# Eight of twenty projection groups computed between the attention's tiles, and values of two heads in one bank

## The edit

Twelve groups (k, v, q0, xb0 to xb2) are left before attention. The eight others (q1, q2, q3, xb3) are computed between attention's tiles, in bank 6, with weights of their own place (in the memory of the recurrence's output, not yet in use) and a transfer of their own; one group is spread over the tiles around each change of turn. VectorE rotates each late q, or copies the late xb, between its output steps of two turns. The value product is written to one bank with both heads (64 partitions each), and the sums with a ones matrix to another: four matmuls of 64 columns instead of two of 128. In layer 1 x is parked without the affine, and ScalarE applies it after the reload, in the merge and at the start of the output projection. The columns of ones in the value tiles, and their fills, go.

```diff
-WIN_CHUNKS = ["kA", "v", "q0", "q1", "q2", "q3", "xb0", "xb1", "xb2", "xb3",
+WIN_CHUNKS = ["kA", "v", "q0", "xb0", "xb1", "xb2", "q1", "q2", "q3", "xb3",
...
+    X_AT = (8, 9, 10, 11, 13, 15)
...
+    LATE = [(n, th) for n in WIN_CHUNKS[6:10] for th in range(2)]
+    LATE_AT = {}
+    for g_, n_th in enumerate(LATE):
+        turn_ = 9 * (g_ - 1) + LAG
+        steps = [(6 * g_ + k, 2) for k in range(4)] if g_ < 2 else [(turn_ - 3, 2), (turn_ - 2, 2), (turn_, 4)]
+        k0 = 0
+        for at, n_ in steps:
+            LATE_AT.setdefault(at, []).append(n_th + (k0, k0 + n_))
+            k0 += n_
...
+    def pe_late(pe, l, cname, th, k0, k1):
+        off = (WIN_CHUNKS.index(cname) - 6) * 128
+        group = ("win", l, cname, th)
+        pe.wait_ge(wlate_in, l)
+        if k0 == 0:
+            pe_bank(pe, group, 6)
+        for kc in range(k0, k1):
+            pe.wait_ge(h_dve if l == 0 and kc >= H_ACT else h_ok, (l, 0, kc, th))
+            ins = pe.matmul(PG(group), wlate[:, kc, off:off + 128], hT[:, kc, tsl(th)], start=(kc == 0), stop=(kc == 7))
+        if k1 == 8:
+            ins.then_inc(grp, group)
...
-        for e_ in range(2):
-            group = ("O", l, c, th, e_)
+        vv = (cvb if kind == "ctx" else vb)[:, kb, g * 64:(g + 1) * 64]
+        for i, lhs in enumerate((vv, onesb[:, 0:64])):
+            group = ("O", l, c, th, i)
             if ti == 0:
-                pe_bank(pe, group, 4 + (2 * (c * 2 + th) + e_) % 3)
-            vv = cvaug[:, g * 2 + e_, kb, :] if kind == "ctx" else vaug[:, g * 2 + e_, kb, :]
-            ins = pe.matmul(PG(group)[:, q0:q1], vv, pt[gi % NPT][:, e_, 0:q1 - q0], start=(ti == 0), stop=(ti == ntl - 1))
-            ins.then_inc(pv_done, (l, gi, e_))
+                pe_bank(pe, group, 4 + i)
+            for e_ in range(2):
+                ins = pe.matmul(PG(group)[64 * e_:64 * e_ + 64, q0:q1], lhs, pt[gi % NPT][:, e_, 0:q1 - q0],
+                                start=(ti == 0), stop=(ti == ntl - 1))
+            ins.then_inc(pv_done, (l, gi, i))
...
         for n in range(8):
+            if tag == "1" and n < 2:
+                act_x_in(act, l, 6 + n)
             act_squares(act, l, tag, kind, 0, n)
...
+    def act_x_in(act, l, n):
+        if l > 0:
+            act.wait_ge(x_in[n], l)
+            act.activation(xT[:, n, :], xT[:, n, :], AF.Identity, bias=V(l - 1, "l2b", n, 1), scale=V(l - 1, "l2g", n, 1)).then_inc(x_ok, (l, n))
...
+            if it in X_AT:
+                act_x_in(act, l, X_AT.index(it))
...
-        if l > 0:
-            for c in range(8):
-                dve.wait_ge(h_ok, (l, 0, c, 1))
-                dve.tensor_scalar(xT[:, c, :], xT[:, c, :], V(l - 1, "l2g", c, 1), ALU.mult, V(l - 1, "l2b", c, 1),
-                                  ALU.add).then_inc(x_ok, (l, c))
+        for g in range(2):
+            dve_late(dve, l, *LATE[g])
...
+                for i in range(2):
+                    group = ("O", l, c, th, i)
+                    dve.wait_ge(pv_done, (l, gi, i))
+                    if i == 0:
+                        dve.tensor_copy(ob, PG(group)).then_inc(by_dve, group)
+                    else:
+                        dve.tensor_scalar(rd, PG(group), esink[:, l, c:c + 1], ALU.add).then_inc(by_dve, group)
+                if c * 2 + th + 2 < len(LATE):
+                    dve_late(dve, l, *LATE[c * 2 + th + 2])
                 dve.wait_ge(by_dve, ("O", l, c, th, 1))
+                dve.reciprocal(rd, rd).then_inc(rd_ok, (l, c, th))
```

More of the change, by code:

```diff
@@ L33 @@
                ("cb", 4), ("clg", 4), ("clb", 4), ("bm", 24), ("l1g", 8), ("l1b", 8), ("fcw", 132),
-               ("fcb", 44), ("l2g", 8), ("l2b", 8), ("sink", 8)]:
+               ("fcb", 44), ("l2g", 8), ("l2b", 8), ("sink", 4)]:
     _VOFF[_n] = _o
@@ L65, in weight_tiles @@
             names += [(("mod", 0, j), 8, 512) for j in range(4)]
-        names += [(("win", l, j), 8, WIN_TILES[j][1]) for j in range(3)]
+        names += [(("win", l, j), 8, WIN_TILES[j][1]) for j in range(2)]
         names += [(("mod", l, j), 8, 512) for j in range(4, 12)]
@@ L89 @@
         WEIGHT_ELEMS += 128 * NFF * 128
+LATE_OFF = WEIGHT_ELEMS
+WEIGHT_ELEMS += 128 * 8 * 512
 class Sig:
@@ L262, in build_program @@
     lrudg = sb("lrudg", [128, 16, 128], BF16)
-    esink = sb("esink", [128, DEPTH, 8], F32)
+    esink = sb("esink", [128, DEPTH, 4], F32)
     fin = sb("fin", [128, 32], F32)
@@ L322, in build_program @@
     vraw = af32(20480, [128, T])
-    vaug = abf(28672, [128, 4, 8, 128])
-    cvaug = abf(36864, [128, 4, 4, 128])
+    vb = abf(28672, [128, 8, 128])
+    cvb = abf(30720, [128, 4, 128])
     ktok = af32(40960, [128, 8, 128])
@@ L396, in weight_source @@
         return wts_d[off:off + 128 * kc * ncols].rearrange("(p k n) -> p k n", p=128, k=kc)
+    wlate = lruT[:, :, :].rearrange("p c t -> p (c t)").rearrange("p (k n) -> p k n", k=8)
     w_end = {}
@@ L416, in build_program @@
     cv_in = sig("cv_in", 16)
+    wlate_in = sig("wlate_in", 16)
     st_k = sig("st_k", 16)
@@ L435, in build_program @@
     pads = sig("pads")
-    ones_ok = sig("ones_ok")
-    vaug_ok = sig("vaug_ok")
+    vb_ok = sig("vb_ok")
     rope_ok = sig("rope_ok")
@@ L502, in build_program @@
     H_ACT = 3
+    X_AT = (8, 9, 10, 11, 13, 15)
     FIRST = ("x0", "m0", "x1", "x2", "x3", "x4", "x5", "x6", "m1", "x7", "m2", "m3")
-    BY_TILE = [(n, th) for j0, j1 in ((0, 4), (4, 6), (6, 10)) for th in range(2) for n in WIN_CHUNKS[j0:j1]]
-    BY_HALF = [(n, th) for th in range(2) for n in WIN_CHUNKS[:10]]
+    BY_TILE = [(n, th) for j0, j1 in ((0, 4), (4, 6)) for th in range(2) for n in WIN_CHUNKS[j0:j1]]
+    BY_HALF = [(n, th) for th in range(2) for n in WIN_CHUNKS[:6]]
+    LATE = [(n, th) for n in WIN_CHUNKS[6:10] for th in range(2)]
[7 more added lines that the diff above has]
+            k0 += n_
     IN_ORDER = (BY_TILE, BY_HALF)
@@ L613, in pe_values @@
         g = c // 2
+        pe.wait_ge(consts, "ones")
         if kind == "ctx":
-            pe.wait_ge(ones_ok, (l, "ctx", 1))
             pe.wait_ge(cv_in, l)
@@ L618, in pe_values @@
         else:
-            pe.wait_ge(vaug_ok, (l, 1))
+            pe.wait_ge(vb_ok, (l, 1))
             q0, q1 = jl * 128 - th * 512, (jh + 1) * 128 - th * 512
         pe.wait_ge(by_act, ("S", l, gi))
-        for e_ in range(2):
-            group = ("O", l, c, th, e_)
+        vv = (cvb if kind == "ctx" else vb)[:, kb, g * 64:(g + 1) * 64]
+        for i, lhs in enumerate((vv, onesb[:, 0:64])):
+            group = ("O", l, c, th, i)
             if ti == 0:
-                pe_bank(pe, group, 4 + (2 * (c * 2 + th) + e_) % 3)
-            vv = cvaug[:, g * 2 + e_, kb, :] if kind == "ctx" else vaug[:, g * 2 + e_, kb, :]
-            ins = pe.matmul(PG(group)[:, q0:q1], vv, pt[gi % NPT][:, e_, 0:q1 - q0], start=(ti == 0), stop=(ti == ntl - 1))
-            ins.then_inc(pv_done, (l, gi, e_))
+                pe_bank(pe, group, 4 + i)
[3 more added lines that the diff above has]
+            ins.then_inc(pv_done, (l, gi, i))
     def pe_attn(pe, l):
@@ L636, in pe_attn @@
                     pe_mod(pe, l, 4 + 2 * c + th, (ti // 2,))
+                for late in LATE_AT.get(gi, ()):
+                    pe_late(pe, l, *late)
             if gi >= LAG:
@@ L973, in act_prepare @@
             act.activation(derl[:, l, 8:16], V(l, "llam", 0, 8), AF.Exp, scale=-1.0).then_inc(pre_act, (l, "exp"))
-            act.activation(esink[:, l, :], V(l, "sink", 0, 8), AF.Exp).then_inc(pre_act, (l, "sink"))
+            act.activation(esink[:, l, :], V(l, "sink", 0, 4), AF.Exp).then_inc(pre_act, (l, "sink"))
         for l in range(DEPTH):
@@ L1245, in dve_prepare, with dve_rope @@
             dve.tensor_scalar(derl[:, l, 0:8], derl[:, l, 0:8], -4.0, ALU.mult).then_inc(pre_dve, "lam")
-    def dve_rope(dve, l, name, th):
+    def dve_rope(dve, l, name, th, buf):
         group = ("win", l, name, th)
-        t1, sh = rt1[th], rsh[th]
+        t1, sh = rt1[buf], rsh[buf]
         if name == "kA":
@@ L1268, in dve_rope, with dve_late @@
         dve.wait_ge(rot_ok, (l, name, th))
+    def dve_late(dve, l, cname, th):
+        if cname[0] == "q":
+            dve_rope(dve, l, cname, th, 0)
+            return
+        group = ("win", l, cname, th)
+        dve.wait_ge(grp, group)
+        dve.tensor_copy(xbpad[:, 3, 2 * th:2 * th + 2, 2:2 + SEG], halves(PG(group))).then_inc(by_dve, group)
+        if th == 1:
+            dve.wait_ge(ld["flag"], 0)
+            dve.wait_ge(by_act, ("win", l, "xb2", 1))
+            dve.wait_ge(by_dve, group)
+            dve.tensor_scalar(xbpad[:, :, 1:4, 0:2], xbpad[:, :, 0:3, SEG:SEG + 2], flag[:, 0:1], ALU.mult)
+            dve.tensor_scalar(xbpad[:, :, 0:3, SEG + 2:SEG + 3], xbpad[:, :, 1:4, 2:3], flag[:, 0:1], ALU.mult).then_inc(xbh_ok, l)
     def dve_attn(dve, l):
@@ L1274, in dve_attn @@
             if name[0] in "kq":
[L1275 to L1279, removed]
-        if l > 0:
-            for c in range(8):
```

(30 more changed lines are left out.)

## The program it belongs to

```python
h = x * (1 + scale1) + shift1
q, k, v, xb, xc = split(h @ w_in)            # 512 | 128 | 128 | 512 | 1024 columns
q, k = axial_rope(q), axial_rope(k)          # latent cores
p = softmax([q.k_ctx / 8, banded q.k_lat / 8, sink])
attn = p[ctx] @ v_ctx + p[band] @ v_lat      # 8 heads of 64; 512 context keys, band of 128
lru  = bi_rglru(dwconv4(xb));  conv = conformer_conv(xc)
merge = sum_b sigmoid(h @ w_merge)_b * (branch_b @ w_branch_b)
x = LN(alpha * x + gate1 * (merge @ w_out))
x = LN(alpha * x + gate2 * ConvFFN(x * (1 + scale2) + shift2))
```

## Baseline

| what | value |
|---|---|
| time, median of 3 runs | 1325.98 us (1325.54 to 1326.12) |
| time of the profiled execution | 1325.0 us, its span 1323.3 us (core 4, the slowest) |
| spans of the other cores | 1317.1 to 1322.4 us |
| busy: TensorE, VectorE, ScalarE | 88%, 62%, 53% |
| mean granted TensorE clock | 0.952 |
| layer 0, 102.0 to 167.5 us (attention): TensorE, ScalarE, VectorE busy | 59.55, 53.03, 41.69 us |
| layer 1, 686 to 723 us (before attention): TensorE, VectorE busy | 29.09, 32.31 us |
| reload of one eighth of x (512 KB), issue to landing | 13.0 us |

### Profiler output for the unedited kernel

How to read it: one execution, slowest core, us unless ns; L and a number is a source line. 1 busy time by engine, 2 the same in 40 slices (tenths; PEclk the granted TensorE clock), 3 DMA queues, 4 the chain that set the end, 5 groups by cost and what they waited for, 6 DMA issues and landing times.

```text
span 1323.3 us, 18896 instructions; the slowest of 8 cores (1317.1 to 1323.3 us)
## 1 busy us (share of the span) xinstructions
PE 1166.5 (88%) x6469; PEld 534.9 (40%) x6578; DVE 823.7 (62%) x1155; ACT 699.0 (53%) x842; POOL 210.6 (16%) x239
## 2 busy tenths in 40 slices
PE   3398869989997999999997987998999799999994
PEld 3243324434443344444443343443444234444443
DVE  2284866757645888871279675765754778876144
ACT  2127857756236665442363785784524666553254
POOL 1411010100000133340014101100000023333000
PEclk9598979989998999999999998999999889999997
DMA  9999933460973066667068991445195325643003
GB/s 213 157 137 231 146 55 62 101 124 1 182 169 64 7 112 107 99 84 120 0 112 106 240 157 36 89 87 108 24 207 121 64 35 105 114 80 66 0 1 127
DMA packets 66892, 134.00 MB, mean 101 GB/s; under 512 B 11568, under 2 KB 46960, under 8 KB 62960
## 3 DMA queue, kind: packets, MB, share of 16 engines
q0 software_dynamic: 45328, 94.51, 45.4%
q1 hardware_dynamic: 21472, 38.28, 10.0%
HBM read 203.22 MB, written 14.71 MB: 165 GB/s over the span
## 4 chain that ended last, share of the span: by engine, by line
PE 72%; DVE 11%; issue 6%; DMA 5%; ACT 5%; DVEq 0%; ACTq 0%; POOLq 0%
PE ps L135 71%; DVE sb_xT L144 4%; ACT sb_arena L141 3%; DMA sb_wsl<-w_in_ext 3%; DVE sb_arena L144 2%; DMA sb_wsl<-w_mod 1%; ACT L141 1%; DVE sb_arena L156 1%; DVE sb_arena L162 1%; DVE sb_xT L150 1%; DMA sb_wsl<-wts 1%; DVE sb_arena L150 1%; PE ps L138 1%; DVE sb_arena L159 1%; DVE sb_arena L147 0%
## 5 line engine op out<-in xcount | busy, mean ns | idle before, releaser
L135 PE MATMUL ps<-sb_hT,sb_wsl 128*128 128x512 bf16 x2690 | 620.2, 385 | 29.7 <-DMA sb_wsl<-w_in_ext 9.7
L135 PEld LDWEIGHTS ps<-sb_hT,sb_wsl 128*128 128x128 bf16 x2752 | 271.4, 99 | 366.5 <-issue 55.8
L150 DVE SCALAR_TENSOR_TENSOR sb_arena<-ps,sb_vecs,sb_arena 128x1020 f32<-128x1020 f32 x176 | 220.2, 1273 | 50.4 <-ACT sb_arena L141 50.1
L141 ACT ACTIVATE sb_arena<-ps,sb_vecs 128x1024 f32<-128x1024 f32 x104 | 123.5, 1189 | 160.6 <-PE ps L135 77.1
L141 ACT ACTIVATE sb_arena<-sb_xT 128x512 bf16<-128x512 f32 x128 | 73.3, 621 | 131.4 <-DVE sb_xT L150 113.6
L135 PE MATMUL ps<-sb_arena 128*128 128x512 bf16 (+7 forms) x591 | 115.6, 339 | 17.9 <-DVE sb_arena L156 12.2
L141 ACT ACTIVATE sb_arena<-ps,sb_hbm 128x512 f32<-128x512 f32 x96 | 65.6, 688 | 117.5 <-PE ps L135 111.6
L150 DVE SCALAR_TENSOR_TENSOR sb_xT<-ps,sb_der,sb_xT 128x512 f32<-128x512 f32 x64 | 47.8, 749 | 127.7 <-PE ps L135 122.7
L168 POOL DMA_DIRECT2D sb_wsl<-wts x63 | 35.1, 557 | 512.9 <-PE ps L135 512.7
L144 DVE TENSOR_TENSOR sb_xT<-sb_xT,sb_arena 128x512 f32<-128x512 f32 x160 | 103.7, 686 | 20.7 <-ACT sb_arena L141 14.1
L141 ACT ACTIVATE sb_arena<-ps 128x512 f32<-128x512 f32 (+4 forms) x140 | 87.3, 643 | 46.7 <-PE ps L135 37.8
(11 more groups left out here) (113 smaller groups left out, 1239.1 us busy)
## 6 DMA issues: line engine op xcount, KB each, us to landing
sb_wsl<-wts POOLq DMA_DIRECT2D x30, 1024.0 KB, 9.7
sb_wsl<-w_mod POOLq DMA_DIRECT2D x24, 1024.0 KB, 19.3
sb_wsl<-wts POOLq DMA_DIRECT2D x24, 768.0 KB, 11.1
sb_upad<-sb_confT SPq DMA_DIRECT2D x128, 71.3 KB, 2.4
xk<-sb_xT SPq DMA_DIRECT2D x16, 512.0 KB, 19.8
sb_xT<-xk SPq DMA_DIRECT2D x16, 512.0 KB, 13.0
sb_arena<-wts POOLq DMA_DIRECT2D x8, 704.0 KB, 13.0
sb_wsl<-wts POOLq DMA_DIRECT2D x8, 704.0 KB, 7.9
```

What stands on the lines that cost most here:

```text
L135: return Ins(self.e and self.e.matmul(out, lhsT, rhs, start=start, stop=stop))
L141: return Ins(self.e and self.e.activation(out=out, in_=in_, func=func, **kw))
L150: return Ins(self.e and self.e.scalar_tensor_tensor(out=out, in0=in0, scalar=scalar, in1=in1, op0=op0, op1=op1))
```

## A guess before measuring

Before attention TensorE bounds layer 0 and VectorE layer 1; inside, TensorE and ScalarE pace each other. Gains of 10.4 us (14 - 5 + 1.4) and 4.9 us (11.5 - 5 + 1.4 - 3), together 15, give 1311 us (1300 to 1321).

## Measured

Run time stayed within half a per cent, up by 0.38%.

| | time, us | spans of the eight cores, profiled execution |
|---|---|---|
| before | 1326.10 (median of 6 runs) | 1317.1 to 1323.3 |
| after | 1330.42 (median of 6 runs) | 1311.8 to 1328.6 |

The ratio of after to before is 1.0038, 95% interval 1.0023 to 1.0053: a small loss, clear of noise, where a gain of 15 us was forecast. Single executions of before were disturbed (up to 1445.63 us); the ratio leaves them out.

What follows compares the result with a forecast made beforehand.

Steps and rivals of the forecast that it cites:

- The transfers: Weight and store transfers: bytes are kept and the late weights are asked for early enough, so nothing enters the sum.
- ScalarE in layer 1: Layer 1, after the reload: ScalarE waits for the last reload of x before its squares, about 3 us lost.
- A turn's growth: Attention, both layers: 64 late matmuls over eight turns, partly hidden, lengthen each turn by about 0.65 us, 5 us a layer.
- The start of attention: Before attention, eight of twenty groups leave: first score 14 us earlier in layer 0, 11.5 us in layer 1.
- The value product in 64 columns: Attention's value product: four matmuls of 64 columns, whose pairs run side by side, at no cost.
- the rival: Attention: 64-column pairs do not overlap, 3.0 us a turn, 32 us of loss, 1358 us; slower was given 0.08.
- Behind the last tile: Before the recurrence: VectorE drains two banks in two operations instead of four, about 1.4 us less.

## Review

### Why the prediction was wrong

Forecast: 1311 us (1300 to 1321), faster. Measured: 1330.42, slower by 0.38%.

**The main cause.** The change won 32.1 us in front of attention and gave all of it back. Waits that it newly provoked decide the sign: TensorE's for modulation weights, slowed by the stores of x beside them, and ScalarE's for the last reload of x. With the stores of x spread over the turns of attention and nothing else altered the kernel took 1320.91 us; with ScalarE's affine of the last two eighths of x moved behind five more pairs of squares it took 1323.93; with both, 1313.75, faster than before by 1.05%. So 16.7 us of the 19.4 us between forecast and result are these two.

**The transfers: the step that failed.** The prediction put nothing into its sum for transfers, because they keep their bytes and the late weights are asked for early enough. The bytes are nearly the same (133.76 MB against 134.00), but attention in layer 1 starts 20.8 us earlier (median first score 700.4 instead of 721.2 us), and with VectorE's affine gone the stores of x no longer wait for it. On core 0 the late weights (those of the eight moved groups), four loads of modulation weights and the 4 MB of stores are now all asked for between 695 and 718 us, three of the loads by 698; before, four such loads were asked for between 703 and 717 us and the stores only from 723 to 734. The modulation weights took 29.8 us to land instead of 19.3, and TensorE stood still for 5.5 us on them and 6.5 us on the late weights (core 0), with the clock granted at 0.50 (1.2 GHz) behind each; the low clock at the start of attention was there before too (0.56), the other was not. With the stores spread over the turns the wait for modulation weights was gone on every core, and they landed after 23.0 us. With the late weights asked for near 665 us and both edits above, the wait for these went too, and the time fell from 1313.75 to 1307.50 us. The waits of the kernel before said nothing of this risk, since none for weights stood inside attention; its DMA engines, busy share 0.99 from 101 to 176 us in layer 0, did.

**The slowest core.** The spans went from 1317.1 to 1323.3 us to 1311.8 to 1328.6. The prediction summed one core's chain; in three of the four neighbouring pairs one core was 11 to 14 us late (with the stores spread 5 to 7), and only the late one counts. Why one core of a pair loses stays open.

**ScalarE in layer 1: right mechanism, half the size.** The forecast gave about 3 us to ScalarE's wait for the last reload of x ahead of its squares. It was 6.2 us (61.7 against 55.5 in the stretch), and nothing with the two affines five pairs later.

**A turn's growth: mis-sized.** Eight late matmuls a turn, 1.75 us, were to lengthen it by 0.65 us; measured 1.4 (8.9 to 10.3, means of two turns; the 8.71 read for the forecast is the shorter of two alternating turns). The bank wait was taken to be worth its full 0.9 us and ScalarE's pace to hide some more, but TensorE had been busy for 15.99 of 17.81 us of two turns, and the bank wait was all that was missing. With all twenty groups in front of attention again and the new value product a turn took 9.06 us, so the late matmuls cost 1.27 of their 1.75 us, and only 0.5 us of them filled idle time. This is 0.8 us a turn over the forecast, 6 us a layer.

**The start of attention.** Layer 0's 14 us were 14.4, as TensorE's width says. Layer 1's 11.5 us were 17.7. The forecast put twelve groups, 21.0 us of TensorE, behind the first rotary step at 690.59 us and so came to 712. But 62 of the projection's matmuls had run by then (from 677.05 us on, core 4). VectorE's chain of rotary steps (the rotation of k and q) sets the start in both kernels. The forecast let four pairs of steps leave it; it is three (q1 to q3, two halves each), and at 2.9 us a step these are 17.4 us. And in the new kernel TensorE still waits 1.90 us for it ahead of the last transposes. This gain, forecast too small, hid the cost of the turns, forecast too small as well. That the sum (1311) came close to what was measured without the two waits (1313.75) is luck: its parts were 6 us and more off on either side.

**The value product in 64 columns: right but for a small cost.** It was taken to be free, because the two narrow matmuls of a pair run side by side; the rival, that they do not, gave 1358 us. Two pairs of 128x384 or 128x512 in a row start 0.16 to 0.22 us apart in attention's last tiles, so the two of a pair run side by side, and the rival falls. What was overlooked is small: TensorE's timeline has 0.24 us from values to sums and 0.32 from sums to the next scores, where 0.21 is the width, about 0.1 us for each change between 128x64 and 64x128. Only a part of this is new, as the kernel before has 0.31 and 0.32 us at its changes between 128x128 and 64x128. New are the step from values to sums and the changes from 128x128 to 128x64: the value product starts 0.09 us behind the last matvec where it was 0.03, and 0.15 us behind the mask's last matmul where it was 0.06 (128 columns; medians of layer 0). The Trainium skill, page "TensorEngine Tiling (Array Packing)", section "Key Properties", says that a change of tiling mode drains the engine; the trace agrees, with 0.1 us.

**Behind the last tile: mis-sized.** The forecast took 1.4 us less before the recurrence, as VectorE empties two banks instead of four. Core 0 needed 8.3 us from TensorE's last value product (175.4) to the first gate (183.71) where it had needed 12.3 (172.5 to 184.80), 4.0 us less, since VectorE no longer works off the outputs of two turns there.

### What to carry to other kernels

When a stage is made to start earlier or run denser, list every transfer that is issued in it, on all queues, and ask what each now meets: equal bytes in less time are a new load, and the first victim can be a load that was never on the chain. An instruction that waits for a reload belongs at the latest place in its engine's order that its consumer allows. Work moved into a stage that looks shared between two engines is priced in full until a run shows idle time there, and the idle time is counted from gaps, not hoped for from the other engine's pace.

### What was not expected of the hardware

- With 4 MB of stores beside them, loads of 1 MB of weights took 29.8 us (median) to land, with the stores spread 23.0, before 19.3.
- Neighbouring cores part under this load: three of four pairs ended 11 to 14 us apart, with the stores spread all four 5 to 7, before 2 to 4, in a kernel whose cores exchange nothing. Which core of a pair loses changed from run to run. The cause is not isolated.
- A standstill of 5.5 us costs more than itself: a granted clock of 0.50 from 735 to 740 us behind it, and 0.53 us recorded for a matmul that has 0.35 elsewhere.
